# Delta heads in two offset streams, with half of the output product between their steps

### What does this kernel compute?

```python
def _mixer_ab(hn, s0, ...):
    qkv, z, b_raw, a_raw, lx, ly = jnp.split(hn @ w_in, cuts, axis=-1)
    ...                                   # conv, silu; q, k normed; 8 heads of 128 x 128
    o, s_new = _gated_delta(q, k, v, beta, g, s0)
    o = _rmsnorm(o, gdn_norm_g) * jax.nn.silu(z)
    ...                                   # RG-LRU branch: hs
    ob = hs * jax.nn.gelu(ly.astype(f32))
    mix = jnp.concatenate([o.reshape(B, L, GDN_WIDTH), ob], axis=-1) @ w_out   # (2048) @ (2048 x 2048)

def _gated_delta(q, k, v, beta, g, s0):   # per head, in chunks
    a = jnp.where(strict, jnp.einsum('nbhcd,nbhsd->nbhcs', kb, kc) * decay, 0.0)
    sol = lax.linalg.triangular_solve(a + eye, rhs, left_side=True, lower=True)
    ...
    def step(s, xs):
        v_new = u_i - w_i @ s
        o_i = (q_i * jnp.exp(g_i)[..., None]) @ s + qk_i @ v_new
        s = s * jnp.exp(g_last) + (k_i * jnp.exp(g_last - g_i)).T @ v_new
        return s, o_i
```

### Which lines change?

- The loop over pairs becomes straight code over 8 heads. Step `h` runs the levels of head `h`, the rest of head `h - 1` and the start of head `h + 1` on one instruction stream; even heads use PSUM banks 0 to 2, odd heads 4 to 6.
- The output product's row tiles 8 to 15 (RG-LRU half) become 128 parts of three matmuls, 8 for each of 16 column tiles, summed in banks 3 and 7 and added to `hT` by VectorE. Each step runs 12 of them between the steps of the heads: three follow the old states' products, none the new states' products or the grams. 24 follow in the last head's rest and 8 in the norm.
- Behind the heads the output product runs over row tiles 0 to 7 alone, one slot for each pair of column tiles.
- ScalarE no longer copies q, k, v to a stage; it also takes over the scaled copies of v and of the beta rows from VectorE. The norm's broadcast to 8 banks becomes 6 and then 2.

```diff
@@ loads (SyncE)
+    def out_w(i):
+        load(S_OUT, i, 0, wov[:, 8 - 8 * (i // 8):16 - 8 * (i // 8), 256 * (i % 8):256 * (i % 8) + 256])
     for i in range(4):
-        load(S_OUT, i, 0, wov[:, 8 * (i % 2):8 * (i % 2) + 8, 256 * (i // 2):256 * (i // 2) + 256])
+        out_w(i)
...
+    out_w(4)
+    out_w(5)
+    ready = {0: (6,), 2: (7,), 3: (8,), 4: (9,), 6: (10,)}
+    for h in range(HG):
+        for i in ready.get(h, ()):
+            out_w(i)
+        new_states(h)
+        if h + 2 < HG:
+            sp.wait_ge(m.o_s2[h % 2], 16 * (h // 2 + 1))
+            sp.wait_ge(m.o_s8[h % 2], 16 * (h // 2 + 1))
+            old_state(h + 2)
+    for i in range(11, 16):
+        out_w(i)
@@ TensorE
-    with pe.Fori(0, HG // 2) as t:
-        heads(t)
...
+    def out_part(i):
+        unit, k = i // 8, i % 8
+        slot, n = unit // 2, unit % 2
+        if k == 0:
+            pe.wait_ge(m.split_done, S_OUT + slot + 1)
+            if unit >= 2:
+                pe.wait_ge(m.out_ev, unit - 1)
+        wh, wl = slot_parts(S_OUT, slot, 8)
+        last = products(ps[:, 3 + 4 * n, 0:NT], wh[:, k, 128 * n:128 * n + 128], wl[:, k, 128 * n:128 * n + 128],
+                        m.Bh[:, 8 + k, :], m.Bl[:, 8 + k, :], k == 0, k == 7)
+        if k == 7:
+            last.then_inc(m.slot_used if n else m.out_mm, 1)
+
+    def levels(h):
+        g = 12 * h
+        level_q(h, 1)
+        out_part(g)
+        if h > 0:
+            value0(h - 1)
+        level_t(h, 1)
+        out_part(g + 1)
+        if h > 0:
+            samples_old(h - 1)
+        out_part(g + 2)
+        out_part(g + 3)
+        level_q(h, 2)
+        if h > 0:
+            state1(h - 1)
+        out_part(g + 4)
+        level_t(h, 2)
+        if h > 0:
+            cross1(h - 1)
+        out_part(g + 5)
+        level_q(h, 3)
+        out_part(g + 6)
+        if h > 0:
+            value1(h - 1)
+        level_t(h, 3)
+        out_part(g + 7)
+        if h > 0:
+            state2(h - 1)
+        level_q(h, 4)
+        if h > 0:
+            samples_new(h - 1, 0)
+        level_t(h, 4)
+        if h > 0:
+            samples_new(h - 1, 1)
+        out_part(g + 8)
+        level_q(h, 5)
+        out_part(g + 9)
+        if h + 1 < HG:
+            keys_rows(h + 1)
+        level_t(h, 5)
+        if h + 1 < HG:
+            grams(h + 1)
+        level_q(h, 6)
+        out_part(g + 10)
+        level_t(h, 6)
+        out_part(g + 11)
+        if h + 1 < HG:
+            first_t(h + 1)
+
+    keys_rows(0)
+    grams(0)
+    first_t(0)
+    pe.wait_ge(m.mixl_done, 1)
+    for h in range(HG):
+        levels(h)
+    value0(HG - 1)
+    for i in range(96, 100):
+        out_part(i)
+    samples_old(HG - 1)
...
     last.then_inc(m.on_sum, 1)
+    for i in range(120, 128):
+        out_part(i)
     pe.wait_ge(m.on_ref, BASE["on_ref"] + 1)
-    for h in range(HG):
-        last = to_all(m.rs8[0:8, :], h, h)
+    for h in range(6):
+        last = to_all(m.rs8[0:8, :], h, h + h // 3)
+    last.then_inc(m.on_mm, 1)
+    pe.wait_ge(m.on_half, BASE["on_half"] + 1)
+    for h in range(6, 8):
+        last = to_all(m.rs8[0:8, :], h, h - 6)
     last.then_inc(m.on_mm, 1)
...
-    with pe.Fori(0, 4) as t:
-        k16(S_OUT, t, *B, None, 0)
+    for j in range(8):
+        wh, wl = slot_parts(S_OUT, j, 8)
+        pe.wait_ge(m.split_done, S_OUT + j + 9)
+        for k in range(8):
+            for n in range(2):
+                last = products(ps[:, 2 * (j % 4) + n, 0:NT], ..., m.Bh[:, k, :], m.Bl[:, k, :], k == 0, k == 7)
+        last.then_inc(m.slot_used, 1)
@@ VectorE
+    def out_add(unit):
+        if unit % 2:
+            dve.wait_ge(m.slot_used, S_OUT + unit // 2 + 1)
+        else:
+            dve.wait_ge(m.out_mm, unit // 2 + 1)
+        x = m.hT[:, unit, :]
+        TT(x, x, ps[:, 3 + 4 * (unit % 2), 0:NT], ADD).then_inc(m.out_ev, 1)
```

More of the change, by code:

```diff
@@ L123 @@
 STEPS = {
-    "pe_steps": """par_tr hist_tr lcs_tr lo_tr cs_tr l2_sum:2 l2_mm:4 cs2_tr scal_tr on_sum on_mm cq_mm kp_rot ck_mm qp_rot:2 ctok_tr:4 ckn_tr ov_mm ov_tr yr_mm""",
+    "pe_steps": """par_tr hist_tr lcs_tr lo_tr cs_tr l2_sum:2 l2_mm:4 cs2_tr scal_tr on_sum on_mm:2 cq_mm kp_rot ck_mm qp_rot:2 ctok_tr:4 ckn_tr ov_mm ov_tr yr_mm""",
     "act_steps": """lam_ln l2_sq:2 l2_rt beta_e a_ln eg_done kde_done on_sq on_rt cq_sq cq_rt cqh_done ck_sq
@@ L127 @@
     "dve_steps": """par_done hist_done lam_abs lcsr_done lo_done ob_done lrow_done
-    csr_done:2 l2_inv ba_done l2_ref a_abs l2_done:3 gc_done l2_done2 dl_done csr2_done nbg_done scal_done on_inv on_ref og_done kpr_done
+    csr_done:2 l2_inv ba_done l2_ref a_abs l2_done:3 gc_done l2_done2 dl_done csr2_done nbg_done scal_done on_inv on_ref on_half og_done kpr_done
     cq_inv cqn_done cql_done kpe_done ck_inv ckv_done ckl_done qra_done qrb_done qp_done yr_inv yr_done""",
@@ L214, in semaphores @@
         "conv_act z_raw z_act ly_raw ly_act gate_mm")
-    m.gate_act, m.mixh_done, m.mixl_done, m.head_end, m.g_stage, m.g_eb = sems(
-        "gate_act mixh_done mixl_done head_end g_stage g_eb")
+    m.gate_act, m.mixh_done, m.mixl_done, m.head_end, m.g_eb, m.out_mm = sems(
+        "gate_act mixh_done mixl_done head_end g_eb out_mm")
     m.g_diff, m.g_dec, m.g_row, m.g_tr, m.g_gram, m.g_bt1 = sems(
@@ L222, in semaphores @@
         "g_v0 g_vn0 g_xs g_xt g_xtr g_s1")
-    m.g_s1c, m.g_x1, m.g_v1, m.g_vn1, m.g_rs, m.g_vs = sems(
-        "g_s1c g_x1 g_v1 g_vn1 g_rs g_vs")
+    m.g_s1c, m.g_x1, m.out_ev, m.g_vn1, m.g_rs, m.g_vs = sems(
+        "g_s1c g_x1 out_ev g_vn1 g_rs g_vs")
     m.g_vns, m.g_vm, m.g_s2, m.g_o, m.g_ds, m.s2_done = sems(
@@ L550, in sync_program, with old_state, new_states @@
     so = a["gdn_s"][0].rearrange("b h k v -> k b h v")
[L552 to L568, removed]
-        heads(t)
-    with sp.Fori(1, 4) as t:
-        for i in range(4):
-            load(S_OUT, i, t, wov[:, 8 * (i % 2):8 * (i % 2) + 8, ds(t * 512 + 256 * (i // 2), 256)])
+    def old_state(h):
+        g = m.g[h % 2]
+        sp.dma_start(g.S8[:], st[:, :, h:h + 1, :].rearrange("k b h v -> k b (h v)")).then_inc(m.s8_full[h % 2], 16)
+    def new_states(h):
+        x, g = h % 2, m.g[h % 2]
+        sp.wait_ge(m.s2_done, h + 1)
+        sp.dma_start(a["gdn_p"][0, 0, h:h + 1, :, :].rearrange("h k v -> (h k) v"), g.S2[:]).then_inc(m.o_s2[x], 16)
+        sp.wait_ge(m.s8_done, h + 1)
+        sp.dma_start(so[:, :, h:h + 1, :].rearrange("k b h v -> k b (h v)"), g.S8[:]).then_inc(m.o_s8[x], 16)
+    old_state(0)
+    old_state(1)
+    out_w(4)
[11 more added lines that the diff above has]
+        out_w(i)
     def mlp_and_inputs(layer, S, S_P, S_G):
@@ L875, in tensor_program @@
     pe.wait_ge(m.scal_done, BASE["scal_done"] + 1)
[L877 to L960, removed]
@@ L961, in tensor_program, with head, keys_rows @@
-    with pe.Fori(0, HG // 2) as t:
-        heads(t)
+    def head(h):
+        return 4 * (h % 2), m.g[h % 2], m.conv[:, h, :], m.conv[:, HG + h, :], m.conv[:, 2 * HG + h, :]
+    def keys_rows(h):
+        b, g, q, k, v = head(h)
+        pe.wait_ge(m.head_end, h + 1)
+        for d, y in ((0, k), (1, v)):
+            for c0, n, c in TOK:
+                tr(ps[0:n, b + d, 128 * c:128 * c + 128], y[:, c0:c0 + n], 128)
+        pe.wait_ge(m.g_row, h + 1)
+        mm(ps[:, b + 2, 0:NT], m.ones[0:8, :], g.rows[0:8, 1, :], True, True)
+        mm(ps[:, b, 384:512], m.ones[0:8, :], g.rows[0:8, 0, 0:128], True, True)
+        mm(ps[:, b + 1, 384:512], m.ones[0:8, :], g.rows[0:8, 0, 128:256], True, True)
+        mm(ps[:, b + 2, NT:NT + NS], m.ones[0:8, :], g.rows[0:8, 0, SEQ:NT], True, True).then_inc(m.g_bb, 1)
@@ new lines, in grams, with first_t @@
+    def grams(h):
+        b, g, q, k, v = head(h)
+        pe.wait_ge(m.g_eb, h + 1)
+        for d, y in ((2, k), (1, q)):
+            for c0, n, c in TOK:
+                last = mm(ps[0:n, b + d, c0:c0 + n], k[:, c0:c0 + n], y[:, c0:c0 + n], True, True)
+        last.then_inc(m.g_gram, 1)
+    def first_t(h):
+        b, g, q, k, v = head(h)
+        pe.wait_ge(m.g_kd, h + 1)
+        pe.wait_ge(m.g_bt1, h + 1)
+        for c in range(2):
+            tr(ps[:, b, 128 * c:128 * c + 128], g.Bt[:, c, :], 128)
+        tr(ps[0:NS, b, 256:NT], g.Bts[0:NS, :], NS).then_inc(m.g_t1, 1)
@@ new lines, in level_q, with level_t @@
+    def level_q(h, n):
+        b, g, q, k, v = head(h)
+        pe.wait_ge(m.g_lt, 6 * h + n)
+        for c in range(2):
+            last = mm(ps[:, b, 128 * c:128 * c + 128], g.AQ[:, 0, 128 * c:128 * c + 128], g.TT[:, 0, c, :], True, True)
+        if n == 1:
+            last = mm(ps[0:NS, b, 256:NT], g.AQ[0:NS, 0, SEQ:NT], g.Ts[0:NS, 0, :], True, True)
+        last.then_inc(m.g_q, 1)
+    def level_t(h, n):
+        b, g, q, k, v = head(h)
+        pe.wait_ge(m.g_qc, 6 * h + n)
+        for c in range(2):
+            mm(ps[:, b + 2, 128 * c:128 * c + 128], g.TT[:, 1, c, :], g.Qs[:, c, :], True, True)
```

(330 more changed lines are left out.)

95 lines of the change are left out of this document (9 added, 86 removed).

### What did one profiled run look like?

The page is one execution under the profiler, slowest core; times in us unless marked ns, Lnnn a source line. Parts: engine busy times, 40 slices in busy tenths (PEclk is TensorE's granted clock), DMA queues, the critical chain, the costliest instruction groups (busy, mean ns, idle before and its releaser), DMA issues.

```text
span 3137.0 us, 52706 instructions
## 1 busy us (share of the span) xinstructions
PE 3027.8 (97%) x21878; PEld 2877.3 (92%) x21878; DVE 1597.8 (51%) x1745; ACT 1138.6 (36%) x1117; POOL 152.0 (5%) x139
## 2 busy tenths in 40 slices
...
GB/s 202 157 155 130 138 29 28 52 99 165 168 165 163 162 168 166 160 167 168 160 150 149 168 114 61 177 146 165 164 165 167 161 165 169 161 163 169 163 155 91
DMA packets 455786, 456.59 MB, mean 146 GB/s; under 512 B 22120, under 2 KB 440105, under 8 KB 455575
## 3 DMA queue, kind: packets, MB, share of 16 engines
...
## 4 chain that ended last, share of the span: by engine, by line
PE 91%; DVE 5%; ACT 2%; issue 1%; POOL 0%; DMA 0%; ACTq 0%; SPq 0%; DVEq 0%; POOLq 0%
PE ps L1308 89%; PE ps L1315 2%; ACT Wh L1338 1%; DVE Wl L1801 1%; DVE TT L2147 0%; DVE ckT L2378 0%; DVE hT L1830 0%; DVE S L2170 0%; DVE mx L2390 0%; DVE Al L1861 0%; DMA xtok<-in_x_prompt 0%; DVE gt L2255 0%; ACT L1338 0%; DVE gt L2253 0%; ACT qkv L1558 0%
## 5 line engine op out<-in xcount | busy, mean ns | idle before, releaser
L1801 DVE TENSOR_TENSOR Wl<-W,Wh 128x2048 fp32r<-128x2048 f32 (+2 forms) x408 | 909.1, 2230 | 1066.3 <-ACT Wh L1338 1065.9
L1338 ACT ACTIVATE Wh<-W 128x2048 fp32r<-128x2048 f32 (+2 forms) x408 | 758.0, 1860 | 1158.6 <-PE ps L1308 1158.3
L1308 PE MATMUL ps<-Ah,Wh 128*128 128x288 f32 x3344 | 992.3, 297 | 16.8 <-DVE Wl L1801 16.8
L1308 PE MATMUL ps<-Ah,Wl 128*128 128x288 f32 x3344 | 989.6, 296 | 0.0
L1308 PE MATMUL ps<-Al,Wh 128*128 128x288 f32 x3344 | 989.4, 296 | 0.0
L1308 PE MATMUL ps<-Bh,Wh 128*128 128x288 f32 x2704 | 798.7, 295 | 11.5 <-DVE Bl L2189 10.3
L1308 PE MATMUL ps<-Bh,Wl 128*128 128x288 f32 x2704 | 798.8, 295 | 0.0
L1308 PE MATMUL ps<-Bl,Wh 128*128 128x288 f32 x2704 | 798.6, 295 | 0.0
L1308 PEld LDWEIGHTS ps<-Ah,Wh 128*128 128x128 f32 x3344 | 629.3, 188 | 22.1 <-DVE Wl L1801 14.2
L1308 PEld LDWEIGHTS ps<-Al,Wh 128*128 128x128 f32 x3344 | 629.7, 188 | 0.6
L1308 PEld LDWEIGHTS ps<-Ah,Wl 128*128 128x128 f32 x3344 | 629.5, 188 | 0.3
...
## 6 DMA issues: line engine op xcount, KB each, us to landing
W<-in_w_up SPq DMA_DIRECT2D x128, 1024.0 KB, 5.3
W<-in_w_down SPq DMA_DIRECT2D x128, 1024.0 KB, 5.5
...
```

What stands on the lines that cost most here:

```text
L1308: return m.nc.tensor.matmul(out, w, x, start=start, stop=stop)
L1338: last = A(x, w, ACT.Copy)
L1801: last = TT(low, w, f(high), SUB)
```

### What were the times without the change?

| | before |
|---|---|
| median of 3 runs | 3135.06 us (3134.7 to 3138.12) |
| profiled execution: time / span | 3139.06 us / 3137.0 us |
| TensorE busy / mean granted clock | 3027.8 us (97%) / 0.967 |
| VectorE busy | 1597.8 us (51%) |
| ScalarE busy | 1138.6 us (36%) |
| chain that ended last | TensorE 91%, VectorE 5%, ScalarE 2%, issue 1% |

### What happened to the run time?

The kernel now needs 0.64% less time.

| | before | after |
|---|---|---|
| median of 4 runs | 3135.38 us | 3117.88 us (3110.51 to 3119.26) |
| ratio to before | | 0.9936, 95% interval 0.9922 to 0.995 |
| span of the profiled execution | 3137.0 us | 3116.9 us |
| mean granted clock of TensorE | 0.967 | 0.980 |

The change makes the kernel about 18 us faster, 0.6%. 61 us were forecast, and the range did not hold the time.

What follows compares the result with a forecast made beforehand. TensorE was taken to set the time before and after the change. The terms -113 (product) + 58 (heads) - 6 (norm) = -61 us gave 3074 us, 3046 to 3104 in 8 of 10 cases.

Steps and rivals of the forecast that it cites:

- The work moved: Dense output product: 384 matmuls moved into gaps of the heads, at 295 ns each, take 113 us off.
- the forecast's term for the heads: Heads' stage: eight steps 252 us, lead-in 14, drain 28, so 294 us where 236 stood; gives back 58 us.
- TensorE decides: Each step of the heads: TensorE's 29 us, not the 20 us chain of one head's levels, sets the time.
- 2.5 us of waits in a step: Each step of the heads: 2.5 us added to TensorE's 29 us for waits between the streams.
- the lead-in and the drain: Ends of the heads' stage: first head's lead-in 14 us, last head's drain with its 24 parts 28 us.
- The forecast's way to slower: Heads: in-order queues make streams and parts wait, clock near 0.7, step 41 us, kernel near 3165 us; slower 0.05.
- The norm: Behind the heads, 32 us: loses about 6 us at a better clock, even with 8 parts in it.

### Why was the prediction wrong?

**The work moved was priced at more than twice its time, on both sides of the sum.** The forecast took 384 matmuls off the dense product at 295 ns each, the mean duration of their records, and so 113 us. The product became 49.7 us shorter, from 206.6 to 156.9 us, which is 129 ns a matmul. Records of 0.29 us start 0.13 us apart in the trace, and 379 matmuls fit into 50 us of the dense stretch before. The forecast had that second number and used it only to compare activity. But 360 of these matmuls come back in the forecast's term for the heads at the same price, 106 us where 130 ns make 47 us. With 130 ns on both sides the sum would have been -57 us (-50 for the product, -1 for the heads, -6 for the norm) in place of -61 us. So this error nearly cancels, and it does not explain the miss.

The Trainium skill's page "TensorE: Matmul & The Clock Gate" keeps the two apart: its section "Single matmul latency" gives (398 + N) / 2.4 ns for a single bf16 matmul of N columns, an estimate of 286 ns for 288 columns, and its section "Back-to-back issue gap" gives N / 2.4 + 2.5 ns for an isolated gap, an estimate of 122.5 ns. The operands here are float32r and not bf16. The trace agrees with the first within 4%, at 295 ns; the second is 6% below the measured 130 ns, which decides here.

**The step that failed is the heads' own time: "TensorE decides", with 2.5 us of waits in a step.** The stretch of the heads, from their first work to the squares for the norm, was forecast to grow by 58 us and grew by 33 us, from 237.1 to 270.3 us. The forecast saw a step as 18.5 us of the head's matmuls at full clock, 10.6 us of parts and 2.5 us of waits, 31.5 us. A step takes 31.2 us (from 416.7 to 603.6 us for six), but that agreement is luck. The head's matmuls are as forecast: 1105 records in the six steps, less 36 a step for the parts, are 148 a step, and 18.6 us at 2.51 us for 20. The 36 matmuls of a step's parts, though, are worth 4.7 us at 130 ns. So waits and a clock below full (0.91 in the mean of the six steps) take some 8 us, where 2.5 us were forecast. For the two other steps, the lead-in and the drain together 105 us were forecast, with the drain's 24 parts at the same wrong price, and 83 us measured.

Without the parts, the forecast's term for the heads is 188 us (294 less 106). Measured are 223 us (270.3 less 47), 36 us more. That is nearly all of the 40 us between the forecast's -61 us and the -21.2 us of these stretches.

**That TensorE's time decides the step is not borne out.** With the parts in the steps issued twice the heads grew by 16.8 us, where the added matmuls are worth 38 us; the clock rose as well, which may hide a part of the cost. With all parts taken out of the steps the heads did not shrink by the parts' 47 us but grew by 22.5 us, at a clock of 0.55 to 0.71. The forecast's way to slower, a clock that stays near 0.7, came about there, and not with the parts in the steps.

**What the forecast left out: the streams alone lose, and the parts pay twice.** With the streams kept and all parts run behind the norm, the kernel took 3192.75 us, 57 us more than before the change, with heads of 292.8 us where the pairs took 237.1 us. One cause lies in the chain of the levels. Before, both heads of a pair took a level in 3.28 us at full clock, as the chain of the kernel before shows (granted clock 1.00 from 411.01 to 427.41 us):

```profile
411.01 2.51 PE ps L1308 x20
413.55 0.70 DVE TT L2147
414.29 2.51 PE ps L1308 x20
```

In the streams one head takes 3.17 us for it (the first head of the changed kernel, at full clock). So each level's latency, matmuls and VectorE's answers, is paid eight times and no longer four times, and the overlap of starts and ends does not win all of it back. This is read from the chains; no run tests it by itself. The other cause is the clock: with one head's small products between waits the granted clock fell to 0.55 to 0.71, an average between the two levels of 1.2 and 2.4 GHz, and a level of the first head took 4.59 us, at a clock of 0.50, in place of 3.17 us.

**The main cause of the measured gain is that the moved matmuls pay twice.** Their time leaves the dense product (-49.7 us), and in the steps they raise the clock so far that the heads become 22.5 us shorter with them than without (270.3 against 292.8 us). The same number of matmuls whose sums nobody reads, at the same places, made the heads 25.5 us shorter (292.8 to 267.2 us) at a clock of 0.88 to 0.97; so it is the activity, not the useful work or another order. The whole account against the kernel before: +55.7 us for the streams, -49.7 us for the product, -22.5 us for the heads at the better clock, -4.7 us in the norm: -21.2 us, where the spans differ by 20.1 us.

The Trainium skill's "TensorE: Matmul & The Clock Gate", section "What's actually happening", says that "the default state is throttled, and activity releases the throttle"; the run with matmuls that nobody reads agrees, with a clock of 0.88 to 0.97 in place of 0.55 to 0.71 and 29.6 us less for the kernel.

**The norm** was forecast as 6 us shorter by a better clock, and became 4.7 us shorter, at a granted clock of 0.74 in place of 0.55. That step held.

**The uneven deal of the parts** was not told apart by the forecast. In the code two parts stand directly behind the old states' products and a third a little later, and none ahead of the new states' products and the grams. With one part behind each of the twelve level products the kernel took 3108.26 us, some 10 us less; TensorE's wait ahead of the grams is 0.90 us there in place of 1.30 us, some 3 us over the steps, and the cause of the rest is not shown.

**What stays open.** How the 55.7 us of the streams divide between the longer chain of levels and the clock is only bounded: with the unread matmuls, at a clock of 0.88 to 0.97, the streams' heads still take 267.2 us, 30 us more than the pairs at 0.69 to 0.77. Whether the pairs would gain as much from unread matmuls, without any streams, wasn't tried; in the lockstep form the two heads use all eight PSUM banks. So the gain is shown against the streams without the parts, and not against pairs kept at a higher clock.
